# Gathering the 64-row products of a hybrid decoder layer, and reordering its front

**Profiler page.** How to read it: one execution, slowest core, us unless ns; L and a number is a source line. 1 busy time by engine, 2 the same in 40 slices (tenths; PEclk the granted TensorE clock), 3 DMA queues, 4 the chain that set the end, 5 groups by cost and what they waited for, 6 DMA issues and landing times.

```text
span 286.5 us, 7025 instructions; the slowest of 8 cores (282.1 to 286.5 us)
## 1 busy us (share of the span) xinstructions
PE 261.5 (91%) x1734; PEld 128.0 (45%) x1734; DVE 181.6 (63%) x551; ACT 194.8 (68%) x383; POOL 188.7 (66%) x191
## 2 busy tenths in 40 slices
PE   0778888989988999999999999999999999999995
PEld 0613455444434354545454544535454544344452
DVE  1513898547476867674838383847576676676772
ACT  2955375969796877767685867768656597397640
POOL 2143993695999895949494867677675744855830
PEclk9999999999999999999999999999999999999999
DMA  5999999956999974748465755645644425423223
GB/s 163 278 319 325 308 309 321 269 169 136 110 320 199 224 191 114 222 108 228 93 174 145 176 162 111 215 115 124 130 99 112 115 78 169 93 68 100 74 110 148
DMA packets 60391, 49.60 MB, mean 173 GB/s; under 512 B 44000, under 2 KB 46272, under 8 KB 60352
## 3 DMA queue, kind: packets, MB, share of 16 engines
q1 hardware_dynamic: 59296, 48.10, 63.6%
q0 software_dynamic: 1056, 1.05, 3.2%
HBM read 31.44 MB, written 8.39 MB: 139 GB/s over the span
## 4 chain that ended last, share of the span: by engine, by line
PE 68%; DVE 8%; issue 8%; ACT 7%; DMA 4%; POOL 1%; SPq 1%; DVEq 0%; ACTq 0%; POOLq 0%
PE p_b L532 34%; PE p_b L755 18%; PE p_b L544 7%; DMA s_st<-w_in 4%; PE p_b L621 3%; ACT s_xn L866 1%; PE p_b L671 1%; PE p_b L707 1%; POOL s_Pbf L1398 1%; PE p_b L710 1%; ACT s_Pff L967 1%; DVE s_ys L1186 1%; PE p_b L689 1%; PE p_b L685 1%; PE p_b L657 1%
## 5 line engine op out<-in xcount | busy, mean ns | idle before, releaser
L532 PE MATMUL p_b<-s_w_in_bf,s_xT 128*128 128x512 bf16 (+1 forms) x680 | 145.4, 359 | 4.3 <-ACT s_w_in_bf L858 1.4
L532 PEld LDWEIGHTS p_b<-s_w_in_bf,s_xT 128*128 128x128 bf16 x680 | 61.8, 97 | 63.9 <-issue 12.2
L1398 POOL TENSOR_TENSOR s_Pbf<-s_Pff,s_EBc 128x512 bf16<-128x512 f32 x32 | 40.3, 1282 | 3.7 <-ACT s_Pff L967 3.6
L967 ACT ACTIVATE s_Pff<-p_b,s_mtmp 128x512 f32<-128x512 f32 x50 | 32.5, 683 | 12.0 <-POOL s_Pbf L1398 10.1
L1414 POOL TENSOR_TENSOR s_mixed<-s_ys,s_gates 128x512 bf16<-128x512 f32 x16 | 20.4, 1273 | 30.6 <-DVE s_ys L1209 30.6
L1407 POOL TENSOR_TENSOR s_mixed<-s_ys,s_gates 128x512 bf16<-128x512 f32 x16 | 20.3, 1268 | 27.4 <-ACT s_gates L939 27.4
L1142 DVE TENSOR_TENSOR s_sT<-p_b,s_par 128x256 bf16<-128x256 f32 x32 | 12.1, 420 | 34.0 <-PE p_b L657 33.9
L755 PE MATMUL p_b<-s_w_out_bf,s_mT 128*128 128x512 bf16 x128 | 28.9, 379 | 0.4 <-ACT s_gates L939 0.4
L755 PE MATMUL p_b<-s_w_out_bf,s_st 128*128 128x512 bf16 x128 | 28.9, 379 | 0.0
L544 PE MATMUL p_b<-s_w_in_bf,s_xT 128*128 128x512 bf16 x88 | 24.7, 433 | 3.3 <-DVE s_xT L1094 2.2
L939 ACT ACT_TABLE_LOAD x16 | 20.5, 1283 | 6.2 <-POOL s_mixed L1407 6.0
(11 more groups left out here) (122 smaller groups left out, 426.1 us busy)
## 6 DMA issues: line engine op xcount, KB each, us to landing
s_xs<-x SPq DMA_DIRECT2D x16, 512.0 KB, 7.0
s_xr<-x SPq DMA_DIRECT2D x12, 512.0 KB, 4.7
out<-s_xr SPq DMA_DIRECT2D x24, 256.0 KB, 2.3
s_st<-w_in SPq DMA_DIRECT2D x8, 512.0 KB, 14.1
s_xr<-w_in SPq DMA_DIRECT2D x6, 512.0 KB, 15.4
s_w_out_bf<-w_in SPq DMA_DIRECT2D x4, 512.0 KB, 11.8
s_st<-w_out SPq DMA_DIRECT2D x4, 512.0 KB, 7.4
out<-s_xs SPq DMA_DIRECT2D x8, 256.0 KB, 2.1
```

The source lines that it names most:

```text
L532: ins = pe.matmul(out[:, 0:n], xT[t % NXT][:, c, :], w_in_bf[:, c, c0:c0 + n], start=c == 0, stop=c == 7)
L967: act.activation(p_buffer(t, which, g), b_scores(t, which)[g][:, :], AF.Exp, bias=mtmp[:, 6:7], scale=1.0).then_inc(a_p, 1)
L1398: pool.tensor_tensor(Pbf[2 * g + which][:, :], p_buffer(t, which, g), EB[:, g * 4:(g + 1) * 4, :].rearrange("p h i -> p (h i)"), ALU.mult) ...
```

**Timings so far.**

| | before |
|---|---|
| time, median of 3 runs | 288.27 us (288.22 to 289.3) |
| span of the profiled execution | 286.5 us (cores 282.1 to 286.5) |
| TensorE (PE) busy | 261.5 us, 91% of the span |
| ScalarE (ACT) busy | 194.8 us, 68% |
| GpSimd (POOL) busy | 188.7 us, 66% |
| VectorE (DVE) busy | 181.6 us, 63% |
| PE busy in 0 to 30 us | 16.86 us |
| PE busy in 30 to 80 us | 45.63 us |
| PE busy in 80 to 240 us | 158.12 us |
| PE busy in 240 to 287 us | 40.84 us |
| granted TensorE clock | 1.000 on the slowest core, 0.998 to 1.000 on all |

**Computes.**

```python
h = rms_norm(x, norm_w)
rq, rk, rv, rg, sq, sk, sv, sg = split(h @ w_in)     # 256,256,512,512,512,128,128,512
rq, rk = rotary(rq), rotary(rk)
# retention, chunks of 128: masked product of a chunk, and a carried state
intra = ((q_c @ k_c.T) * decay) @ v_c
cross = (q_c * xi) @ state;  state = chunk_decay * state + (k_c * zeta).T @ v_c
ro = group_norm(intra + cross) * ret_norm_w * silu(rg)
# sliding-window attention over the own and the previous block of 128
q, k = rms_norm(sq, q_norm_w), rms_norm(sk, k_norm_w)
logits = q @ k.T / 8 + rel_bias[bucket(i - j)]       # masked to 0 <= i - j < 128
so = softmax([logits, sink])[..., :-1] @ v * silu(sg)
out = x + concat(ro, so) @ w_out
```

**Change tried.**

- In slots 1 to 11 `scores_prev` and `ret_scores` follow `scores_cur` at once, ahead of `proj_v`. The retention scores go to the two banks of the gates instead of those of the scores.
- The exponentials have four float buffers in all slots instead of two in most; the rotary tables of tiles from 4 on share two buffers, and ScalarE computes a slot's four exponentials in one go.
- VectorE masks the retention scores before it rotates the new tile; the denominators of both halves are added first, then one reciprocal serves both.
- Front: weights are stored by piece in DRAM, so that a piece is one contiguous 512 KB; the parameters come in two parts; the rotary table's first part comes after the weights of q and k. The 128 products of the position bias are split in two, with the transposes of x's tile 0 between, and the first projections are interleaved with the transposes of tiles 1 to 3. ScalarE loads its exponential table before x lands.
- In the first slots ScalarE's casts of the last gate weights and GpSimd's rotation have moved.

```diff
-        Pf = [Pff[:, 0:512], Pff[:, 512:1024], rt[0][:, :], rt[1][:, :]]
+        Pf = [Pff[:, 0:512], Pff[:, 512:1024], rt[2][:, :], rt[3][:, :]]
...
         def b_ps(t):
+            if 0 < t < TAIL:
+                return [B_RG, B_SG]
             return L_PS if t >= TAIL else B_PS
...
         def p_buffer(t, which, g):
-            if which and 0 < t < LAG:
-                return xr[2][:, g * 512:(g + 1) * 512]
-            return Pf[2 * which + g] if t >= TAIL else Pf[g]
+            return Pf[2 * which + g]
...
-                src = (wout_d if matrix else win_d).rearrange("(c p) n -> p c n", p=128)
-                sp.dma_start(out=wslot[piece_slot(n)][:, :].rearrange("p (c n) -> p c n", c=chunks),
-                             in_=src[:, first:first + chunks, c0:c0 + cols]).then_inc(dw[piece_slot(n)], 16)
+                sp.dma_start(out=wslot[piece_slot(n)][:, :], in_=w_d[n, :, :]).then_inc(dw[piece_slot(n)], 16)
...
             def scores_prev(t):
-                if t != TAIL:
-                    pe.wait_ge(v_dv, 2 * t)
                 for g in range(2):
+                    if t < TAIL:
+                        pe.wait_ge(v_dv, 2 * t - 1 + g)
+                    if t > TAIL and g == 0:
+                        pe.wait_ge(v_dv, 2 * t)
...
             def ret_scores(t):
                 wait_qkT(pe, t)
-                pe.wait_ge(a_p, n_scores(t) + 2)
+                if 0 < t < TAIL:
+                    pe.wait_ge(a_gr, t)
+                    pe.wait_ge(a_gs, t)
+                else:
+                    pe.wait_ge(a_p, n_scores(t) + 2)
...
-            for i in range(128):
...
+            bias_products(0)
             pe.wait_ge(v_ident, 1)
             transpose_x(0)
+            bias_products(1)
+            project_tiles([0], P_QK, C_QK, 512, range(0, 2), p_qk)
             transpose_x(1)
-            project_tiles([0, 1], P_QK, C_QK, 512, range(0, 6), p_qk)
+            project_tiles([1], P_QK, C_QK, 512, range(0, 2), p_qk)
+            project_tiles([0, 1], P_QK, C_QK, 512, range(2, 6), p_qk)
             transpose_x(2)
-            project_tiles([2], P_QK, C_QK, 512, range(0, 6), p_qk)
-            project_tiles([0, 1, 2], P_QK, C_QK, 512, range(6, 8), p_qk)
+            project_tiles([0, 1], P_QK, C_QK, 512, range(6, 8), p_qk)
+            project_tiles([2], P_QK, C_QK, 512, range(0, 4), p_qk)
             transpose_x(3)
+            project_tiles([2], P_QK, C_QK, 512, range(4, 8), p_qk)
             proj_qk(3)
...
                 proj_qk(f)
                 scores_cur(t)
-                proj_v(f)
                 if t == 0:
+                    proj_v(f)
...
                 if t > 0:
                     scores_prev(t)
+                    ret_scores(t)
+                    proj_v(f)
                     proj_rg(t)
-                    ret_scores(t)
                     proj_sq(f)
...
                 exps(t, 0)
+                if t > 0:
+                    exps(t, 1)
...
                 if t == 0:
                     cast(sg[0])
+                    cast(sg[1])
                 if t < LAG:
                     qk_norm(f)
                 if t == 0:
-                    for n in sg[1:]:
-                        cast(n)
+                    cast(sg[2])
+                    cast(sg[3])
...
-                denominators(t, 0)
+                denominators(t)
                 divide(t, 0)
-                denominators(t, 1)
                 divide(t, 1)
```

More of the change, by code:

```diff
@@ L40 @@
 ROPE_W = 72
-P_NW, P_RW, P_QW, P_KW, P_SK, P_RB, P_ID, P_MC, P_N = 0, 8, 16, 80, 144, 152, 408, 536, 664
+P_NW, P_RW, P_QW, P_KW, P_SK, P_ID, P_RB, P_MC, P_N = 0, 8, 16, 80, 144, 152, 280, 536, 664
 W_FRONT = [(0, c0, 512, c, 2) for c0 in (C_QK, C_SQ) for c in (0, 2, 4, 6)]
@@ L148, in build_nc @@
     x_d = din("x", [SEQ, D_MODEL])
-    win_d = din("w_in", [D_MODEL, D_IN])
-    wout_d = din("w_out", [D_MODEL, D_MODEL])
+    w_d = din("w_pieces", [len(PIECES), 128, 1024])
+    wout_d = din("w_out", [D_MODEL // 2, D_MODEL])
     par_d = din("par", [128, P_N])
@@ L261, in b_skv, with rope_table @@
             return P_SKV[f] if f < LEAD else B_SKV
+        def rope_table(f):
+            return rt[f if f < 4 else f % 2]
         def b_scores(t, which):
@@ L301, in build_nc @@
         d_mTr, d_mTs = sems("mT_ret mT_swa")
-        d_par, d_ohb = sems("par_in ohb_in")
+        d_par, d_bias, d_ohb = sems("par_in bias_in ohb_in")
         d_out = [sem(f"out{i}") for i in range(2 * NXR)]
@@ L387, in load_xr @@
                     wait_cast(sp, last, PIECES[last][4] - 1)
-                    if t == 2:
-                        sp.wait_ge(g_p, n_scores(LAG))
                 else:
@@ L395, in load_rope @@
             def load_rope(part):
-                lo, hi = ((0, LEAD), (LEAD, NT))[part]
+                lo, hi = ((0, LEAD + 1), (LEAD + 1, NT))[part]
                 sp.dma_start(out=rope[:, lo * ROPE_W:hi * ROPE_W],
@@ L400, in load_piece @@
             def load_piece(n):
-                matrix, c0, cols, first, chunks = PIECES[n]
                 before = [m for m in range(n) if piece_slot(m) == piece_slot(n)]
@@ L452, in sp_program @@
             sp.dma_start(out=t1[0:96, 0:264], in_=ohb_d).then_inc(d_ohb, 16)
-            sp.dma_start(out=par[:, :], in_=par_d).then_inc(d_par, 16)
+            sp.dma_start(out=par[:, 0:P_RB], in_=par_d[:, 0:P_RB]).then_inc(d_par, 16)
             load_x(1)
@@ L456, in sp_program @@
             load_piece(qk[0])
-            load_rope(0)
+            sp.dma_start(out=par[:, P_RB:P_N], in_=par_d[:, P_RB:P_N]).then_inc(d_bias, 16)
             load_x(2)
@@ L462, in sp_program @@
             load_piece(qk[3])
+            load_rope(0)
             load_w(0, C_SQ)
             load_x(4)
-            load_rope(1)
             load_w(0, C_SKV)
@@ L471, in sp_program @@
             load_w(0, C_SG)
+            load_rope(1)
             turn_x(LEAD + 1)
@@ L579, in proj_rg @@
                     pe.wait_ge(a_qnT, 2)
-                if 0 < t <= TAIL:
+                if 0 < t < TAIL:
+                    pe.wait_ge(v_sT, 2 * t + 1)
+                if t == TAIL:
                     pe.wait_ge(a_gr, t)
@@ L588, in proj_sg @@
                     pe.wait_ge(a_vb, 1)
-                if 0 < t <= TAIL:
+                if 0 < t < TAIL:
+                    pe.wait_ge(v_sT, 2 * t + 2)
+                if t == TAIL:
                     pe.wait_ge(a_gs, t)
@@ L728, in out_part @@
                     pe.wait_ge(a_p, n_scores(out_slot(u) + 1))
-                if u < TAIL - LAG and hf == 1:
-                    pe.wait_ge(v_sT, 2 * out_slot(u) + 2)
                 if TAIL - LAG <= u < NT - 2:
@@ L761, in output, with bias_products @@
                 out_part(u, 1)
+            def bias_products(half):
+                for i in range(64):
+                    ins = pe.matmul(B_E[half][:, i * 8:(i + 1) * 8], oh_bf[:, 127 - 64 * half - i:255 - 64 * half - i],
+                                    rb3[:, :], start=True, stop=True)
+                ins.then_inc(p_e, 1)
             pe.wait_ge(v_oh, 1)
             pe.wait_ge(v_rb, 2)
-            for i in range(128):
[L767 to L770, removed]
+            bias_products(0)
             pe.wait_ge(v_ident, 1)
             transpose_x(0)
+            bias_products(1)
+            project_tiles([0], P_QK, C_QK, 512, range(0, 2), p_qk)
             transpose_x(1)
-            project_tiles([0, 1], P_QK, C_QK, 512, range(0, 6), p_qk)
+            project_tiles([1], P_QK, C_QK, 512, range(0, 2), p_qk)
+            project_tiles([0, 1], P_QK, C_QK, 512, range(2, 6), p_qk)
             transpose_x(2)
-            project_tiles([2], P_QK, C_QK, 512, range(0, 6), p_qk)
-            project_tiles([0, 1, 2], P_QK, C_QK, 512, range(6, 8), p_qk)
+            project_tiles([0, 1], P_QK, C_QK, 512, range(6, 8), p_qk)
+            project_tiles([2], P_QK, C_QK, 512, range(0, 4), p_qk)
             transpose_x(3)
+            project_tiles([2], P_QK, C_QK, 512, range(4, 8), p_qk)
             proj_qk(3)
@@ L951, in exps @@
                     if t == 1 and which:
-                        wait_cast(act, sg[2], 1)
+                        act.wait_ge(v_rot, LEAD)
                     if t == 1 and not which:
                         act.wait_ge(g_p, g + 1)
-                    if 1 < t < LAG:
+                    if 1 < t <= TAIL:
                         act.wait_ge(g_p, n_scores(t - 1) + 2 * which + g + 1)
[L957 to L962, removed]
                     if t > TAIL and not (which and g):
@@ L992, in act_program @@
             sq, sg = pieces_of(0, C_SQ), pieces_of(0, C_SG)
+            act.wait_ge(v_set, 2)
+            act.activation(warm[:, :], eps5[:, :], AF.Exp)
             norm_stat(0)
@@ L1038, in act_program @@
                 exps(t, 0)
+                if t > 0:
+                    exps(t, 1)
                 if f < NT:
                     copy_v(f)
-                if t == 0:
-                    norm_stat(f + 2)
```

(48 more changed lines are left out.)

**Outcome.** Run time went up by 1.4%.

The changed kernel took 291.51 us in the median of 4 runs, against 288.25 us for the kernel before beside it; the ratio is 1.0135, with a 95% interval of 1.0084 to 1.0185. It is slower: by some 3.9 us at that ratio, by 3.3 us between the two medians. The ratio compares fast runs alone and leaves out one slow run of the changed kernel, 298.35 us, in which one core's granted clock fell to 0.981.

A forecast was written before the change was run, and what follows sets the result against it. TensorE, busy 158.12 of 160 us from 80 to 240 us, was taken as the bound, so only shortening its own work helps there. Sum: 288.3 - 4.4 + 1.0 + 0.5 - 2.7 = 282.7 us, range 279.5 to 286.0.

The forecast's parts named there:

- The start of the front: Ahead of slot 0: an earlier start at 13 us, mostly swallowed by waiting for weights because the DMA engines are saturated.
- 2.7 us of gain for the front and slot 0: Front and slot 0: most of a 1.39 us wait and over half of a 1.43 us wait go, together about 2.7 us.
- The rest of the front: Tiles 0 and 1 finish before tile 2; x's tile 3 is transposed before tile 2's products end; most of 1.39 us goes.
- The contiguous pieces: Weight loads in the front: contiguous pieces might bring something, which the prediction did not count.
- a 1.43 us wait for a cast: Front and slot 0: the earlier cast should take away over half of this wait.
- The gathered products: Eleven slots: one 64-row group instead of three saves two entries and two exits, 0.4 us a slot, 4.4 us in all.
- 0.1 for a wait on the division: Previous block's scores wait for banks the last division leaves: 0.1 us or less per slot, 1 us in all.
- half a microsecond less for GpSimd's sake: Slots 1 and 2: GpSimd is nearly full, so perhaps half a microsecond of the gain is lost there.
- The other side that the prediction named: Late divisions and gate activations stall scores_prev and ret_scores 0.9 us in each of eleven slots, giving 291 us; slower had 0.05.

**Why the prediction was wrong.**

**The start of the front was the step that failed.** The prediction counted 2.7 us of gain for the front and slot 0. It held that a start at 13 us would mostly be swallowed by waiting for weights, the DMA engines being saturated, and gave the moved load of the rotary table no term at all: it put that at nothing without a reason, and didn't follow who waits for the table. Its load had gone behind the four pieces of q and k. GpSimd wants that table for two spreads which stand in its list ahead of three weight casts, so it stood still for 9.88 us and made those casts at 24.31 us, while VectorE had cast its halves of two of the same pieces from 18.45 on. TensorE waited 4.49 us for them and went on at 25.14; the first scores of slot 0 came at 59.55 us in the median of the cores instead of 52.1. The first projection came at 15.81 us, not at 13. This is the main cause of the slower time, shown both ways: with that load alone put back the ratio to the kernel before fell from 1.0135 to 0.9975, some 4.6 us (285.42 us, where the kernel before took 286.11 on the same chip), and with that load alone moved in the kernel before its time rose from 286.11 to 294.16 us. With the load left late and only GpSimd's casts put ahead of the spreads the ratio was 0.9971, so it is the order of GpSimd's list that turns a late table into late weights.

**The rest of the front was said to help, and costs.** Finishing tiles 0 and 1 first and transposing x's tile 3 earlier did take away the wait of 1.39 us for that tile's transpose. But with the whole front of before put back, and only the changes in the slots and the stored pieces kept, the kernel took 283.96 us, 0.5% or 1.5 us less than with the new front and an early table. Whether VectorE's wait for the second part of the parameters (4.45 us in the changed kernel) is the cause stays open. With the first copy and cast put ahead of it the first projection came at 13.06 us instead of 16.68, but in the traced execution the first scores came no sooner (54.2 us against 54.15); the ratio to the kernel before, 0.9914 (0.9875 to 0.9954) on another chip, does look faster than 0.9975 (0.9955 to 0.9995).

**The contiguous pieces** were not counted, rightly: with the old front they gave first scores at 52.45 us, against 52.1 before.

**Slot 0** was to win over half of a 1.43 us wait for a cast; it won 1.50 us, 13.14 to 11.64.

**The gathered products were mis-sized.** The mechanism was right: an entry into and an exit from a group of 64-row products cost about 0.1 us each, and two of each were to be saved in a slot, 0.4 us, less 0.1 for a wait on the division. In slots 4 to 11 a slot fell from 15.29 to 15.11 us only. The wait on the division wasn't there: it ended 1.92 us after the slot's start. The cost was in the waits themselves, three instructions ahead of the retention products and three ahead of v's projection (`proj_v`), though what they wait for had long been done. With five of these waits moved ahead of the group and the sixth taken out, the products unchanged, the group took 0.65 us instead of 0.91, and the slot 14.87: 0.42 below before, which is the 0.4 that was counted. Ahead of the group, behind eight products of 0.22 us each, the moved waits cost nothing that shows.

**Slots 1 to 3** were to give half a microsecond less for GpSimd's sake. They lost 0.67 us against before instead of gaining, and not for GpSimd: TensorE's waits of 1.8 us for it are gone. In their place are waits for VectorE, 1.9 us for its scaling of q and 1.1 us for the division, which in these early slots stands behind that scaling and the normalisation in its list. What moved the scaling is not shown.

**In all:** the front and slot 0 were put at -2.7 us and came to +5.76 - 1.50 = +4.3 on the slowest cores; slots 1 to 11 were put at -2.9 and came to +0.67 - 1.21 = -0.5. With 0.1 us won in the tail that is the 3.6 us between the spans. The other side that the prediction named, stalls of 0.9 us in each of eleven slots, came to 291 us, nearly the measured time, by luck: in slots 4 to 11 there were no such stalls, and the loss lay ahead of slot 0.

**What to carry to other kernels.**

A load that is moved must be followed to its first reader, and from there down that engine's list: what stands behind the reader waits too, however early its own data are. When short products are brought together, put every wait that may be put there ahead of the first of them, and look in the trace whether the weight loads still run under the products before. That holds where what is awaited is done by then: in slots 1 to 3, where it wasn't, each wait put ahead cost 0.62 to 0.87 us. And time the parts of a bundle apart: here the slots' part gained 0.8% and was hidden by one moved line.

**What the runs showed of the hardware.**

- Wait instructions between short products have a price though nothing is awaited: three ahead of four retention products and three behind them cost about 0.25 us a slot (0.91 us with them, against 0.65 us for the same products with five of them ahead of the group and one left out), and the trace shows it only as idle time of the weight loads put down to "issue" (0.24 and 0.19 us). The Trainium skill ("TensorE: Matmul & The Clock Gate", section "Step-by-step: what each phase is for") says that TensorE pulls weight loads ahead of products still running. The trace agrees in the run with the waits ahead, where the loads began at 153.46 us under scores that began at 153.23.
- In the front TensorE's products came at half their later pace though the clock granted in the profile's rows is 1.00 there: in the changed kernel six products took from 25.14 to 27.66 us, 0.42 us each, and sixteen from 37.20 to 40.65, 0.22 each. The first pace is that of the 1.2 GHz level, the second that of 2.4 GHz, and TensorE had stood idle for 4.49 us ahead of the first. With the table's load put back the pace had doubled by the products at 25.58 (eight in 1.72 us), while in the changed kernel the eight at 30.12 still took 3.37. So part of what the late load cost may be pace and not waiting. The moved load's 8.1 us in the kernel before, for a wait of 6.9 us, may hold some of this; no run separates it.
